# First stage of a hybrid decoder block: order of the row loads, of the weight blocks and of the convolution

## The edit

Rows all go by SyncE's queue in the order of their use; ScalarE issues none. The halo is loaded as 2 rows in place of 128, and its chain works on 2 partitions. The norm's weights come as one row of 4 KB in place of a 512 KB array, and two matmuls against a row of ones spread them over the partitions. The identity for the transposes comes in f32 by SyncE's queue and is cast by VectorE. GpSimd issues the first weight blocks between its reciprocal roots. The lists of ScalarE, VectorE and TensorE in j = 0 are put in another order; the convolution of tg 0 and 1 is moved behind the loop over tg, that of tg 2 and 3 into j = 1 (with two more buffers for gb, lent by `gub`), and the `mem` tiles behind the groups of j = 1. The diff, cut to its core:

```diff
-ON_ACT = [i for i in NORM if i < 17 and i % 4 in (0, 3)]
+ON_ACT = [1, 2, 5, 9, 13]
...
+        def gbuf(j, tg):
+
+            return gub[:, tg - 2, :] if j == 0 and tg >= 2 else gbs[:, tg % 2, :]
...
         def pe_prog(e):
-            e.wait_ge(s_ident, 16)
+
+            e.wait_ge(s_const, 3)
+            e.wait_ge(s_grow, 16)
+            for cg in range(2):
+                e.matmul(out=psf[cg][:, :], lhsT=ones1, rhs=grow[0:1, cg * 512:(cg + 1) * 512],
+                         start=True, stop=True).then_inc(s_gp, 1)
+            e.wait_ge(s_idb, 1)
             for i in (0, 1, 2, 3, 16):
                 pe_transpose(e, i)
             for tg in range(4):
...
                 e.wait_ge(s_hTd, n_dve(done))
                 pe_group(e, "gc", 0, tg)
                 pe_group(e, "xa", 0, tg)
+                pe_group(e, "za", 0, tg)
+                if tg == 0:
+                    e.wait_ge(s_hTd, n_dve(NORM[:5]))
+                    pe_halo(e, 0)
                 if tg < 3:
                     pe_transpose(e, 4 * tg + 4)
                     pe_transpose(e, 4 * tg + 5)
-                pe_group(e, "za", 0, tg)
-                if tg == 0:
-                    e.wait_ge(s_hTa, n_act(NORM[:5]))
-                    pe_halo(e, 0)
+                pe_group(e, "gb", 0, tg)
                 if tg < 3:
                     pe_transpose(e, 4 * tg + 6)
                     pe_transpose(e, 4 * tg + 7)
-                pe_group(e, "gb", 0, tg)
-            pe_transpose(e, 17)
-            pe_transpose(e, 18)
             for j in range(1, 8):
                 if j == 3:
                     pe_kv(e)
...
                 for tg in range(4):
                     pe_group(e, "za", j, tg)
                     pe_group(e, "gb", j, tg)
+                if j == 1:
+                    pe_transpose(e, 17)
+                    pe_transpose(e, 18)
             for j in range(8):
                 for tg in range(4):
                     pe_group(e, "zb", j, tg)
...
         def act_prog(e):
-            for i in (1, 3, 5, 7, 9, 11):
-                e.dma_start(out=xst(i), in_=x_d[i * 128:(i + 1) * 128, :]).then_inc(s_x[i], 16)
             e.wait_ge(s_const, 1)
             e.activation(out=sqj[:, 1, 0:1], in_=mhalf[:, 0:1], func=AF.Square).then_inc(s_sq, 1)
             e.wait_ge(s_sq, 1)
 
         def act_main(e):
-            for i in (0, 1, 2, 3, 16):
+            for i in (0, 1, 2, 3):
                 act_square(e, i)
-            act_back(e, 0)
-            act_back(e, 3)
-            act_back(e, 16)
-            for i in range(4, 8):
-                act_square(e, i)
+            act_back(e, 1)
+            act_square(e, 16)
+            act_back(e, 2)
+            act_square(e, 4)
             for tg in range(4):
-                if tg == 1:
-                    for i in range(12, 16):
-                        act_square(e, i)
                 act_gc(e, 0, tg)
                 if tg < 3:
-                    act_back(e, 4 * tg + 4)
+                    act_square(e, 4 * tg + 5)
                 act_evict(e, ("za", 0, tg), mixT[:, 0, tg * 512:(tg + 1) * 512], AF.Silu)
                 if tg == 0:
                     act_halo(e, 0)
                 if tg < 3:
-                    act_back(e, 4 * tg + 7)
+                    act_square(e, 4 * tg + 6)
+                    act_back(e, 4 * tg + 5)
                 act_gb(e, 0, tg)
-                if tg == 0:
-                    for i in range(8, 12):
-                        act_square(e, i)
-                if tg == 2:
-                    act_square(e, 17)
-                    act_square(e, 18)
-
-            e.wait_ge(s_hn, len(NORM))
-            e.wait_ge(s_sq, len(NORM) + 1)
+                if tg < 3:
+                    act_square(e, 4 * tg + 7)
+                if tg < 2:
+                    act_square(e, 4 * tg + 8)
             for j in range(1, 8):
                 if j == 3:
                     for c in range(8):
                         act_evict(e, ("k", c, 0), kT[:, c, :], AF.Copy, width=256)
                     for c in range(8):
                         act_evict(e, ("vt", c, 0), vT[:, c, :], AF.Copy, width=256)
+                if j == 2:
+
+                    e.wait_ge(s_hn, len(NORM))
+                    e.wait_ge(s_sq, len(NORM) + 1)
...
         def dve_prog(e):
-            for i in (0, 1, 2, 3):
-                dve_hn(e, i)
-            dve_back(e, 1)
-            dve_back(e, 2)
+            e.wait_ge(s_ident, 16)
+            e.tensor_copy(out=ident[:], in_=ident32).then_inc(s_idb, 1)
+            for cg in range(2):
+                e.wait_ge(s_gp, cg + 1)
+                e.tensor_copy(out=gmixb[:, cg * 512:(cg + 1) * 512], in_=psf[cg][:, :]).then_inc(s_gmixb, 1)
+            dve_hn(e, 0)
+            dve_hn(e, 1)
+            dve_back(e, 0)
+            dve_hn(e, 2)
+            dve_hn(e, 3)
+            dve_back(e, 3)
             dve_hn(e, 16)
-            for i in range(4, 8):
-                dve_hn(e, i)
+            dve_back(e, 16)
+            dve_hn(e, 4)
             for tg in range(4):
+                if tg < 3:
+                    dve_hn(e, 4 * tg + 5)
                 dve_y(e, 0, tg)
                 if tg == 0:
                     dve_yh(e, 0)
                 if tg < 3:
-                    dve_back(e, 4 * tg + 5)
+                    dve_back(e, 4 * tg + 4)
+                    dve_hn(e, 4 * tg + 6)
+                    dve_hn(e, 4 * tg + 7)
                     dve_back(e, 4 * tg + 6)
-                if tg == 1:
-                    for i in range(12, 16):
-                        dve_hn(e, i)
-                dve_conv(e, 0, tg)
-                if tg == 0:
-                    for i in range(8, 12):
-                        dve_hn(e, i)
-                if tg == 2:
-                    e.wait_ge(s_gmem, 16)
-                    dve_hn(e, 17)
-                    dve_hn(e, 18)
-            dve_back(e, 17)
-            dve_back(e, 18)
+                    dve_back(e, 4 * tg + 7)
+                if tg < 2:
+                    dve_hn(e, 4 * tg + 8)
+            dve_conv(e, 0, 0)
+            dve_conv(e, 0, 1)
             for j in range(1, 8):
                 for tg in range(4):
                     dve_y(e, j, tg)
                     if tg == 0:
                         dve_yh(e, j)
+                    if j == 1 and tg < 2:
+                        dve_conv(e, 0, 2 + tg)
+                if j == 1:
+                    e.wait_ge(s_gmem, 16)
+                    dve_hn(e, 17)
+                    dve_hn(e, 18)
...
         def pool_prog(e):
-            e.dma_start(out=ident[:], in_=ident_d).then_inc(s_ident, 16)
             e.memset(mhalf[:], -0.5).then_inc(s_const, 1)
             e.memset(onesb[:], 1.0).then_inc(s_const, 1)
-            pool_blocks(e, 0, 5)
-            e.wait_ge(s_const, 2)
-            for i in (0, 1, 2, 3, 16, 4, 5, 6, 7):
+            e.memset(ones1, 1.0).then_inc(s_const, 1)
+            e.wait_ge(s_const, 3)
+            pool_rs(e, 0)
+            pool_blocks(e, 0, 1)
+            pool_rs(e, 1)
+            pool_rs(e, 2)
+            pool_blocks(e, 1, 2)
+            pool_rs(e, 3)
+            pool_blocks(e, 2, 4)
+            for i in (16, 4, 5, 6, 7, 8, 9, 10, 11):
                 pool_rs(e, i)
-            for tg in range(4):
-                if tg == 1:
-                    for i in range(12, 16):
-                        pool_rs(e, i)
+            pool_blocks(e, 4, 6)
+            for i in (12, 13, 14, 15):
+                pool_rs(e, i)
+            pool_blocks(e, 6, 7)
+            pool_mix(e, 0, 0)
+            pool_blocks(e, 7, 8)
+            for tg in range(1, 4):
                 pool_mix(e, 0, tg)
-                if tg == 0:
-                    for i in range(8, 12):
-                        pool_rs(e, i)
-                if tg == 1:
-                    pool_blocks(e, 5, 7)
-                if tg == 2:
-                    pool_rs(e, 17)
-                    pool_rs(e, 18)
-            loaded = 7
+            loaded = 8
             bi = 4
             for j in range(1, 8):
                 for half in range(2):
...
         def sp_prog(e):
-            sp_x(e, 0)
-            e.dma_start(out=gmixb, in_=gmixb_d).then_inc(s_gmixb, 16)
-            for i in (2, 16, 4, 6):
+            e.dma_start(out=grow[0:1, :], in_=gmix_d).then_inc(s_grow, 16)
+            e.dma_start(out=ident32, in_=ident_d).then_inc(s_ident, 16)
+            for i in (0, 1, 2, 3, 16, 4, 5, 6, 7, 8, 9, 10, 11):
                 sp_x(e, i)
+            e.dma_start(out=convw[:], in_=convw_d).then_inc(s_convw, 16)
             e.dma_start(out=gmem[:], in_=gmem_d).then_inc(s_gmem, 16)
             e.dma_start(out=gx[:], in_=gx_d).then_inc(s_gx, 16)
-            e.dma_start(out=convw[:], in_=convw_d).then_inc(s_convw, 16)
             e.dma_start(out=lng[:], in_=lng_d).then_inc(s_lng, 16)
             e.dma_start(out=lnb[:], in_=lnb_d).then_inc(s_lnb, 16)
+            for i in (12, 13, 14, 15, 17, 18):
```

(72 more changed lines are left out.)

## The program it belongs to

```python
h = rms_norm(x, norm_mix_g)                    # x * rsqrt(mean(x*x) + EPS) * g
gb, gc, xa, za, u, v, zb = split(h @ w_in)     # 1024 columns each
a = gb * causal_depthwise_conv(gc * xa, conv_w) * silu(za)          # 3 taps along the rows
b = gelu(u) * chunked_gating(layer_norm(gelu(v))) * silu(zb)
x = x + concat([a, b]) @ w_out
m = rms_norm(mem, norm_mem_g)                  # 256 rows, keys and values of the attention
x = x + cross_attention(rms_norm(x, norm_x_g), m)
out = rms_norm(x, norm_final_g)
```

## The kernel as it stood

| | before |
|---|---|
| median of 3 runs | 751.75 us (750.49 to 752.42) |
| profiled execution: own time | 752.79 us |
| its span (slowest core; all cores) | 751.1 us (747.2 to 751.1) |
| TensorE busy | 694.3 us, 92% of the span |
| VectorE, ScalarE, GpSimd busy | 355.9, 307.1, 177.8 us |
| mean granted TensorE clock, slowest core | 0.978 |
| one eviction of a projection group by ScalarE, 128x512, mean | 0.60 us |

### Profiler output for the unedited kernel

How to read it: one execution, slowest core, us unless ns; L and a number is a source line. 1 busy time by engine, 2 the same in 40 slices (tenths; PEclk the granted TensorE clock), 3 DMA queues, 4 the chain that set the end, 5 groups by cost and what they waited for, 6 DMA issues and landing times.

```text
span 751.1 us, 12330 instructions; the slowest of 8 cores (747.2 to 751.1 us)
## 1 busy us (share of the span) xinstructions
PE 694.3 (92%) x3777; PEld 340.7 (45%) x3848; DVE 355.9 (47%) x814; ACT 307.1 (41%) x636; POOL 177.8 (24%) x337
## 2 busy tenths in 40 slices
PE   1579999999999999999999999879999999999983
PEld 0345445644444445544444444334454454445431
DVE  1577446053563551000465666544555555555542
ACT  2574223322222225555556566524333433443331
POOL 2453333011412312000455444410101010101000
PEclk9989999999999999999999999989999999999986
DMA  8941987303286614220066630220112112211201
GB/s 224 279 159 30 137 108 108 57 1 57 34 137 96 94 35 71 32 38 1 5 101 99 102 62 15 68 75 0 57 57 95 74 57 82 87 57 58 85 28 56
DMA packets 25408, 56.73 MB, mean 76 GB/s; under 512 B 2944, under 2 KB 7040, under 8 KB 25344
## 3 DMA queue, kind: packets, MB, share of 16 engines
q0 software_dynamic: 16848, 27.60, 24.6%
q1 hardware_dynamic: 7632, 25.20, 9.7%
q10 hardware_dynamic: 864, 3.15, 1.4%
HBM read 75.13 MB, written 8.39 MB: 111 GB/s over the span
## 4 chain that ended last, share of the span: by engine, by line
PE 83%; issue 4%; DVE 3%; POOL 3%; DMA 3%; ACT 2%; POOLq 0%; DVEq 0%; SPq 0%; ACTq 0%
PE ps L304 45%; PE ps L387 15%; PE ps L423 8%; PE ps L406 7%; DMA sb_mixT<-xh 3%; PE ps L327 2%; POOL sb_regB L972 1%; PE psT L415 1%; PE psT L398 1%; PE ps L341 1%; PE ps L349 1%; ACT sb_regB L562 1%; PE psT L362 1%; PE ps L373 1%; DVE sb_regB L779 1%
## 5 line engine op out<-in xcount | busy, mean ns | idle before, releaser
L304 PE MATMUL ps<-sb_regA,sb_regB 128*128 128x512 bf16 x1745 | 398.7, 380 | 2.5
L304 PEld LDWEIGHTS ps<-sb_regA,sb_regB 128*128 128x128 bf16 x1792 | 171.6, 97 | 200.6 <-issue 3.7
L387 PE MATMUL ps<-sb_wout,sb_mixT 128*128 128x512 bf16 x496 | 117.0, 387 | 3.3 <-DVE sb_mixT L785 2.3
L535 ACT ACTIVATE sb_regB<-ps 128x512 bf16<-128x512 f32 x128 | 75.3, 600 | 105.6 <-PE ps L304 105.0
L961 POOL TENSOR_TENSOR sb_mixT<-sb_mixT,sb_regB 128x512 bf16<-128x512 bf16 x32 | 36.9, 1152 | 177.2 <-DVE sb_regB L764 170.4
L387 PEld LDWEIGHTS ps<-sb_wout,sb_mixT 128*128 128x128 bf16 x512 | 50.1, 99 | 61.2 <-issue 7.0
L535 ACT ACTIVATE sb_mixT<-ps 128x512 bf16<-128x512 f32 x64 | 38.2, 597 | 80.7 <-PE ps L304 80.5
L770 DVE TENSOR_TENSOR sb_mixT<-sb_mixT,sb_regB 128x512 bf16<-128x512 bf16 x32 | 13.6, 425 | 116.6 <-ACT sb_regB L535 116.6
L562 ACT ACTIVATE sb_regB<-psT,sb_regB 128x128 bf16<-128x128 bf16 x128 | 48.1, 456 | 50.6 <-POOL sb_regB L976 50.6
L757 DVE SCALAR_TENSOR_TENSOR sb_regB<-sb_regB,sb_convw 128x512 bf16<-128x512 bf16 x64 | 63.8, 997 | 7.0 <-DVE sb_regB L757 0.5
L736 DVE TENSOR_TENSOR sb_regB<-ps,sb_regB 128x512 bf16<-128x512 f32 x32 | 22.1, 690 | 86.1 <-PE ps L304 86.1
(11 more groups left out here) (86 smaller groups left out, 568.3 us busy)
## 6 DMA issues: line engine op xcount, KB each, us to landing
sb_regB<-w_in POOLq DMA_DIRECT2D x56, 256.0 KB, 6.4
sb_regA<-x SPq DMA_DIRECT2D x16, 512.0 KB, 3.3
out<-sb_regA SPq DMA_DIRECT2D x16, 512.0 KB, 2.7
sb_mixT<-x SPq DMA_DIRECT2D x10, 512.0 KB, 16.2
sb_wout<-w_kv POOLq DMA_DIRECT2D x4, 1024.0 KB, 17.1
sb_wout<-w_out POOLq DMA_DIRECT2D x4, 1024.0 KB, 12.2
sb_mixT<-x ACTq DMA_DIRECT2D x6, 512.0 KB, 17.7
sb_wout<-w_qt POOLq DMA_DIRECT2D x1, 2048.0 KB, 19.1
```

What stands on the lines that cost most here:

```text
L304: ins = e.matmul(out=ps[:, :], lhsT=wblk[:, slot, k, :], rhs=hT[:, k, 2 + tg * 512:2 + (tg + 1) * 512], start=(k == 0), stop=(k == 7))
L387: ins = e.matmul(out=psf[BIG[t % NS2][cg]][:, :], lhsT=mixT[:, jc, t * 128:(t + 1) * 128], rhs=wout[:, jc, cg * 512:(cg + 1) * 512], start ...
L535: e.activation(out=out, in_=psf[n % 3][:, 0:width], func=func).then_inc(s_of[g[0]], 1)
```

## Measured

New time over old: 1.017, so slower.

| | before | after |
|---|---|---|
| median | 751.81 us (750.49 to 752.42) | 764.61 us (763.13 to 765.35) |
| span of the profiled execution, slowest core | 751.1 us | 763.7 us |
| start of the first matmul group | 26.6 us | 22.1 us |
| start of j = 1 | 71.6 us | 83.3 us |
| TensorE busy | 694.3 us | 709.3 us |

The ratio of the times is 1.017, 95% interval 1.0148 to 1.0192: slower by 12.8 us.

A forecast was written before the change was run, and what follows sets the result against it. TensorE was taken to bound the kernel from j = 1 on. A first group at 19.7 us plus 52 us of row groups gave 71.6 us, no gain; with some 3.4 us for the low clock, 755 us, range 748 to 761.

The forecast's parts named there:

- What counts is the start of j = 1.: From j = 1 on TensorE bounds the kernel and its work stays; j = 1 began at 71.6 us before.
- these transposes only move: The `mem` transposes, put behind the groups of j = 1, were claimed only to move; no size was given.
- The first group starts at 19.7 us.: The first matmul group of j = 0 was to start at 19.7 us, 7 us earlier than before.
- 12.5 us was forecast for its rows: With the rows loaded first, the fourth tile was to land near 12.5 us.
- the fourth tile's chain: Ahead of the first group: square and root 2.3 us, multiply 1.3, transpose about 1, copy 0.7.
- A row group takes 14.5 us at full clock, of which TensorE works some 9.: In j = 0, gc, gb, their evictions and two tiles' chains follow one another: 14.5 us, three times.
- Over all four groups the term: Row groups of j = 0: three of 14.5 us, a fourth of 7 us, 1.4 us low clock at start: 52 us.
- The waits may lower the clock, worth 1.7 us each, 5 us in all.: At three row group boundaries in j = 0, waits lower TensorE's clock, some 1.7 us each, unless short transposes keep it up.
- the weighing: Both cases, clock falling at the boundaries (5 us in all) or kept up, were weighed into 755 us.

## Afterwards

### Why the direction was right and the size was not

The main cause: in the new order ScalarE takes each tile's squares between evictions, so that from the end of one row group's last projection (gb) to the start of the next one's first (gc), eviction, square, root, multiply, transpose and copy run one after the other with TensorE waiting (6.6 us at the first boundary), and the waits put TensorE at its lower clock. With the squares alone moved a row group ahead the kernel took 747.8 us, 4.7 us less than the kernel before on the same chip (752.6 us), where the changed one takes 764.6 us, 12.8 us more than the kernel before (751.8 us).

The prediction was that the time is settled by when the second column group (j = 1) begins, that an earlier start is lost again to this order, and that the end is 755 us (748 to 761). It is 764.6 us. The step that failed most is the low clock behind the waits: it was weighed as a case and reckoned in with some 3.4 us, and it cost 6.9 us.

- *What counts is the start of j = 1.* Right: it moved by 11.7 us, and with 0.9 us of transposes of the `mem` tiles, moved behind it, this is the difference of the spans, 12.6 us. The prediction said that these transposes only move; but they left the stretch that it adds up, and its sum lacks their 0.9 us.
- *The first group starts at 19.7 us.* It started at 22.1 us, 2.4 us later. The landings were near the forecast: the fourth tile's square began at 12.99 us, where 12.5 us was forecast for its rows. What failed is the sum behind it: it took the fourth tile's chain as if it were alone, a multiply 2.3 us behind the square's start, at 15.3 us. The multiply began at 17.04 us, 1.7 us later, because roots and multiplies of the four tiles hold each other up and come only every 2.1 us (last section), and GpSimd issued a weight block in between (0.61 us, from 14.75 us); no run took the two apart. From there to the first group it was 5.0 us, as forecast. With the loads changed alone and the old order kept, the start at 21.3 us was still worth 4.7 us.
- *A row group takes 14.5 us at full clock, of which TensorE works some 9.* Right in mechanism and near in size: with the waits filled by matmuls, which kept the clock up, the second and third took 15.3 and 14.9 us. Over all four groups the term was some 2.3 us short (54.3 us against 52). Of these, 0.6 us are the slow matmuls at the start of the first group, which cost that much more than in the profile of the run with filled waits.
- *The waits may lower the clock, worth 1.7 us each, 5 us in all.* The clock did fall, at each boundary. The prediction weighed this as a case that might not come, if the short transposes kept the clock up, and put some 3.4 us into its number. They didn't keep it up: in the changed kernel the second, third and fourth row group ran at a mean granted clock of 0.80, 0.80 and 0.75, part of the time at 2.4 and part at 1.2 GHz. Filling the waits with matmuls took the time from 764.6 to 758.0 us, which is 7.3 us when each is set against the kernel before on its own chip. In the profiles the second to fourth row group were 2.1 to 2.2 us shorter with the waits filled, and the first 0.5 us from its gb on, where the first filled wait stands: 6.9 us. In the second and third this is 1.7 us for gc, as forecast, and 0.4 to 0.5 us for the last transpose, which also ran at the low clock (1.0 us in place of 0.6); in the fourth, which has no chain, it is the slow matmuls alone (the run of 48 took 12.7 us in place of 10.5 us). So of the 3.5 us missing, 1.6 us are the weighing and 1.9 us the size.

Together 2.4 + 2.3 + 3.5 = 8.2 us: 75 us forecast for the start of j = 1, 83.3 us measured. With the 0.9 us of the `mem` transposes this is all but some 0.5 us of the 9.6 us between 755 and 764.6 us. No part came from the late convolutions: from 80 to 300 us TensorE was busy all the time.

The Trainium skill (TensorE: Matmul & The Clock Gate, "HAM oscillation — how this bites in real kernels") tells of a kernel in which TensorE waits for a transfer behind every burst of matmuls and starts each next burst at the slower clock. The traces agree that the clock falls anew at each boundary: 24 matmuls behind one took 7.7 and 7.5 us in the changed kernel, and 5.3 us with the waits filled. They differ in the kind of wait: here there were three short ones with transposes between them, the longest 2.5 us. What a filled wait gives back is read from these two kernels, not from the page.

### What to carry to other kernels

Where engines work through fixed lists, ask of each step of a preparation chain whether its input was there long before, and put it ahead of the work that only frees a buffer: here the rows had landed, and the squares stood behind evictions. Here a chain that ends in the engine that bounds the kernel cost twice, once as a wait and once as a low clock behind it (7.3 us of the 12.8 us went when the waits were filled), so count the second when such waits lie close together. And judge an earlier load by itself: here it was worth 4.7 us, and the reordering that came with it cost 17.5 us (4.7 us gained with the loads alone, 12.8 us lost with both).

### What the runs showed of the hardware

GpSimd's small root operations stretch while VectorE multiplies. From the timelines of the changed kernel, GpSimd's first step of the root for the tiles 0 to 3, and the weight block that it issued ahead of the last:

```profile
9.61 0.19 POOL L971 TENSOR_SCALAR sb_regB<-sb_regB 128x1 f32<-128x1 f32 x1 [8.17 <-ACT sb_regB L544]
...
11.28 0.67 POOL L971 TENSOR_SCALAR sb_regB<-sb_regB 128x1 f32<-128x1 f32 x1
...
13.01 1.09 POOL L971 TENSOR_SCALAR sb_regB<-sb_regB 128x1 f32<-128x1 f32 x1 [0.35 <-ACT sb_regB L544]
...
14.75 0.61 POOL L988 DMA_DIRECT2D sb_regB<-w_in  x1
...
15.43 0.80 POOL L971 TENSOR_SCALAR sb_regB<-sb_regB 128x1 f32<-128x1 f32 x1
```

and VectorE's multiplies of the tiles 0 to 2 on the same core:

```profile
10.62 1.28 DVE L733 SCALAR_TENSOR_TENSOR sb_regB<-sb_mixT,sb_regB 128x1024 bf16<-128x1024 f32 x1 [3.41 <-POOL sb_regB L974]
12.76 1.28 DVE L733 SCALAR_TENSOR_TENSOR sb_regB<-sb_mixT,sb_regB 128x1024 bf16<-128x1024 f32 x1 [0.86 <-POOL sb_regB L974]
...
14.89 1.28 DVE L733 SCALAR_TENSOR_TENSOR sb_regB<-sb_mixT,sb_regB 128x1024 bf16<-128x1024 f32 x1 [0.25 <-POOL sb_regB L974]
```

The same 128x1 operation took 0.19 us with VectorE idle, and 0.67, 1.09 and 0.80 us when it started during a multiply, ending each time within 0.07 us of the multiply's end (11.90, 14.04 and 16.17 us). So the first step of a root that falls into a neighbouring tile's multiply ended only with it, and the multiplies came 2.1 us apart though one takes 1.28 us. The Trainium skill (SBUF — State Buffer, "SBUF: two separate sides") states that VectorE and GpSimd share a port pair which the one that starts first holds for its whole instruction, a VectorE operation with two SBUF inputs among them; the trace agrees. Whether another engine for the root would bring the first group forward was not tried.

The granted clock also fell without a long single wait: in the changed kernel the longest wait of TensorE for another engine at a boundary was 2.5 us, transposes of 0.6 and 1.0 us stood between the waits, and the next row groups ran at a mean granted clock of 0.80, 0.80 and 0.75. With the waits filled by matmuls it was 1.00.
